# Modulation weights through the weight ring, and another row order of the second expert matrix

## The diff under test

The sixteen modulation blocks become chunks of the plan (`gm`), and SyncE loads them into the ring between the `w_in` chunks, as many after each of the twelve `gg`, `mr` and `mp` chunks as `GM_AFTER` says. GpSimd loads none. VectorE makes all sixteen products after the pooling work. ScalarE no longer waits for `gm_done` ahead of the `mp` jobs. In the expert stage, the second matrix is loaded with rows p and p + 128 of each 256-row block on partition p, where it was rows 2p and 2p + 1, and the four transposes of the activations read contiguous columns, where they read every second one.

```diff
--- before.py
+++ after.py
@@ -47,10 +47,8 @@
 OUT_SLOTS = [XC, XC + 1, ACC, ACC + 1]
 EARLY = [UT, UT + 1, WIN, WIN + 1, TMP, TMP + 1, TMP + 2, TMP + 3]
 WSLOTS = NSLOT
-RING_CHUNKS = 4 + 2 * HEADS + 4 + 12 + 1 + 8
-GM_SLOTS = [ROWS_AT, M2, XC, XC + 1]
-GM_AT = [0, 1, 0, 1, 0, 1, 0, 2, 3, 0, 2, 3, 0, 2, 3, 0]
-GM_EARLY = 7
+RING_CHUNKS = 4 + 2 * HEADS + 4 + 12 + 16 + 1 + 8
+GM_AFTER = [0, 0, 1, 1, 2, 2, 2, 2, 2, 2, 1, 1]
 
 
 ROWS1 = [("c", 8), ("c_ctx", 8), ("norm_pre_mix", 8), ("norm_post_mix", 8), ("norm_pre_ffn", 8),
@@ -73,8 +71,12 @@
     plan += [("xr", j, "A") for j in range(4)]
     for s in range(2 * HEADS):
         plan += [("lru", s, None), ("xr", s + 4, "A") if s < 4 else ("xp", s - 4, "A")]
-    for kind in ("gg", "mr", "mp"):
-        plan += [(kind, c, "A") for c in range(4)]
+    gm = 0
+    for n, kind in enumerate(("gg",) * 4 + ("mr",) * 4 + ("mp",) * 4):
+        plan += [(kind, n % 4, "A")]
+        for _ in range(GM_AFTER[n]):
+            plan += [("gm", gm, None)]
+            gm += 1
     plan += [("pw", g, "A") for g in range(4)]
     plan += [("rs", n, "A") for n in range(8)]
     plan += [("pp", c, "V") for c in range(4)]
@@ -220,7 +222,6 @@
         xres_landed, b2_landed = sem("xres_landed"), sem("b2_landed")
         w_used = sem("w_used")
         mod_landed = [sem(f"mod_landed{n}") for n in range(KT)]
-        gm_landed = [sem(f"gm_landed{q}") for q in range(4)]
         mod_used, mod_turned, gm_done, uT_act, uT_dve = (
             sem(n) for n in ("mod_used", "mod_turned", "gm_done", "uT_act", "uT_dve"))
         modrow_ready, coef_read, wo_landed, wo_done = (
@@ -258,7 +259,7 @@
         number, reads = {}, {"A": 0, "V": 0}
         read_at = []
         for kind, n, reader in plan:
-            if kind == "lru":
+            if kind in ("lru", "gm"):
                 continue
             number[kind, n] = len(read_at)
             reads[reader] += 1
@@ -277,7 +278,10 @@
         chunks, chunk_no = [], {}
         for kind, n, _ in plan:
             c = None
-            if kind == "xr" and n % 2 == 0:
+            if kind == "gm":
+                k, h = n // 2, n % 2
+                c = [(w_mod[k * P:(k + 1) * P, (h + 1) * CW:(h + 2) * CW].rearrange("p (a n) -> p a n", a=1), 0)]
+            elif kind == "xr" and n % 2 == 0:
                 c = [(cols(w_in, n // 2), 0)]
             elif kind == "lru":
                 h, d = n // 2, n % 2
@@ -305,6 +309,8 @@
             kind, m = next(key for key, c in chunk_no.items() if c == n)
             if kind == "lru":
                 return gates_done, m + 1
+            if kind == "gm":
+                return gm_done, m + 1
             if kind in ("xr", "pw"):
                 m += {"xr": 1, "pw": 3}[kind]
             return job_done, number[kind, m] + 1
@@ -328,7 +334,7 @@
             if c < 8:
                 return I["exp_w1"][0, ds(e, 1), c * P:(c + 1) * P, :].rearrange("a p (q n) -> p (a q) n", q=2)
             r = c % 4 * 256
-            return I["exp_w2"][0, ds(e, 1), r:r + 256, :].rearrange("a (p k) n -> p (a k) n", p=P)
+            return I["exp_w2"][0, ds(e, 1), r:r + 256, :].rearrange("a (k p) n -> p (a k) n", p=P)
 
         def load_vectors(eng, names):
 
@@ -456,15 +462,6 @@
             g.memset(xz[:, :, 0:PAD], 0.0)
             g.memset(xz[:, :, PAD + ROW:PROW], 0.0).then_inc(pads_ready, 1)
 
-            pool.wait_ge(mod_used, KT)
-            for n in range(16):
-                k, h, q = n // 2, n % 2, GM_AT[n]
-                if n == GM_EARLY:
-                    pool.wait_ge(lru_done, 2 * HEADS)
-                if q in GM_AT[:n]:
-                    pool.wait_ge(gm_done, max(m for m in range(n) if GM_AT[m] == q) + 1)
-                pool.dma_start(slot(GM_SLOTS[q]), w_mod[k * P:(k + 1) * P, (h + 1) * CW:(h + 2) * CW]).then_inc(gm_landed[q], 16)
-
             unit = ident[:, :].rearrange("p (q e) -> p e q", q=4)
 
             def bias_rows_of(e):
@@ -531,6 +528,8 @@
             pe.wait_ge(consts_ready, 1)
             pe.wait_ge(vecs_landed, 16 * 13)
             for kind, n, _ in plan:
+                if kind == "gm":
+                    continue
                 if kind == "lru":
                     h, d = n // 2, n % 2
                     w = arrive("lru", n)[:, 0:1024].rearrange("p (q k n) -> p q k n", q=2, k=2)
@@ -714,7 +713,7 @@
                 if first:
                     pe.wait_ge(items_ready, 1)
                 for j in range(4):
-                    turned = nc.tensor.transpose(psum[7][:, j * P:(j + 1) * P], actf[:, j // 2 * 256 + j % 2:j // 2 * 256 + 256:2], ident[:, :])
+                    turned = nc.tensor.transpose(psum[7][:, j * P:(j + 1) * P], actf[:, j * P:(j + 1) * P], ident[:, :])
                 turned.then_inc(actT_done, 1)
                 if not last:
                     turn_tokens(i + 1)
@@ -842,8 +841,6 @@
             a.activation(x1b[:, :], x1b[:, :], ACT.Gelu_apprx_tanh).then_inc(gelu_ready, 1)
 
             for kind, dst in (("mr", m1), ("mp", m2)):
-                if kind == "mp":
-                    act.wait_ge(gm_done, GM_EARLY)
                 for c in range(4):
                     b = job_of(kind, c)
                     a.activation(dst[:, c * 512:(c + 1) * 512], b[:, :], ACT.Tanh, scale=0.5).then_inc(read_act, 1)
@@ -1016,21 +1013,8 @@
                         link(ins)
                 ins.then_inc(conv_done, 1)
 
-            def mod_product(n):
-
-                k, h, q = n // 2, n % 2, GM_AT[n]
-                dve.wait_ge(gm_landed[q], 16 * GM_AT[:n + 1].count(q))
-                w, s_k = slot(GM_SLOTS[q]), sT[:, 32 * k:32 * k + 1]
-                if k == 0:
-                    v.tensor_scalar(acc[h], w, s_k, None, ALU.mult).then_inc(gm_done, 1)
-                else:
-                    dve.wait_ge(gm_done, n - 1)
-                    v.scalar_tensor_tensor(acc[h], w, s_k, acc[h], ALU.mult, ALU.add).then_inc(gm_done, 1)
-
             for j in range(4):
                 conv(j)
-                if j < 3:
-                    mod_product(j)
 
             for s in range(2 * HEADS):
                 h, d = s // 2, s % 2
@@ -1063,8 +1047,6 @@
                 dve.wait_ge(lru_done, s + 1)
                 if s < 4:
                     conv(s + 4)
-                else:
-                    mod_product(s - 1)
 
             pos = slotno[:, 0:ROW]
             for gi, w in enumerate((2, 4, 8, 16)):
@@ -1097,8 +1079,16 @@
                 v.tensor_tensor(xs, p[:, :, 8:72], xs, ALU.subtract).then_inc(pool_ready, 1)
                 dve.wait_ge(pool_ready, gi + 1)
 
-            for n in range(GM_EARLY, 16):
-                mod_product(n)
+            for n in range(16):
+                k, h = n // 2, n % 2
+                c = chunk_no["gm", n]
+                dve.wait_ge(ring_landed[c % RING], landed[c])
+                w, s_k = chunk_of("gm", n), sT[:, 32 * k:32 * k + 1]
+                if k == 0:
+                    v.tensor_scalar(acc[h], w, s_k, None, ALU.mult).then_inc(gm_done, 1)
+                else:
+                    dve.wait_ge(gm_done, n - 1)
+                    v.scalar_tensor_tensor(acc[h], w, s_k, acc[h], ALU.mult, ALU.add).then_inc(gm_done, 1)
 
             dve.wait_ge(gelu_ready, 1)
             v.tensor_tensor(x1b[:, :], vtokb[:, :], x1b[:, :], ALU.mult).then_inc(yrnn_ready, 1)
```

## The computation

```python
def modulate(u, shift, scale):
    return u * (1 + scale) + shift
...
def mixer(u, n_rows, h0_f, h0_b, w_in, conv_w, conv_b, wa, ba, wx, bx, lam,
          pool_w, pool_scale, w_rnn_proj, w_pool_proj, w_out):
    proj = u @ w_in
    x_rnn, g_rnn, x_pool, m_rnn, m_pool = jnp.split(
        proj, [D_RNN, 2 * D_RNN, 2 * D_RNN + D_POOL, 2 * D_RNN + D_POOL + D_MODEL], axis=-1)
    h_f, h_b = recurrent_states(x_rnn, conv_w, conv_b, wa, ba, wx, bx, lam, h0_f, h0_b)
    y_rnn = (h_f + h_b).astype(u.dtype) * jax.nn.gelu(g_rnn)
    y_pool = pool_mixer(x_pool, n_rows, pool_w, pool_scale)
    merged = jax.nn.sigmoid(m_rnn) * (y_rnn @ w_rnn_proj) + jax.nn.sigmoid(m_pool) * (y_pool @ w_pool_proj)
    return merged @ w_out, h_f, h_b

def moe(h, w_r, b_r, w1, b1, w2, b2):
    ...
    for e in range(N_EXPERTS):
        z = h @ w1[e] + b1[e]
        glu = jnp.minimum(z[:, :D_FF], SWIGLU_LIMIT)
        lin = jnp.clip(z[:, D_FF:], -SWIGLU_LIMIT, SWIGLU_LIMIT)
        act = glu * jax.nn.sigmoid(SWIGLU_ALPHA * glu) * (lin + 1)
        out = out + comb[:, e:e + 1] * (act @ w2[e] + b2[e])
    return out
...
        mod_lat = (jax.nn.silu(c) @ w_mod[l] + b_mod[l])[:, None, :]
        mod_ctx = jax.nn.silu(c_ctx) @ w_mod[l] + b_mod[l]
        sh1, sc1, g1, sh2, sc2, g2 = jnp.split(mod_lat, 6, axis=-1)
...
        x = x + g1 * rmsnorm(m_lat, norm_post_mix[l])
...
        v_lat = modulate(rmsnorm(x, norm_pre_ffn[l]), sh2, sc2).reshape(-1, d)
        f_lat = moe(v_lat, *moe_w).reshape(bsz, seq, d)
        x = x + g2 * rmsnorm(f_lat, norm_post_ffn[l])
    return x
```

## The kernel as it stood

| | |
|---|---|
| time, median of 3 runs | 1369.89 us (1368.9 to 1370.21) |
| time of the profiled execution | 1369.89 us |
| its span | 1368.1 us |
| TensorE (PE) busy | 1290.2 us (94%) |
| VectorE (DVE) busy | 347.7 us (25%) |
| ScalarE (ACT) busy | 215.9 us (16%) |
| bytes moved by DMA | 488.56 MB, mean 357 GB/s |
| chain that ended last | PE 53%, DMA 36% (expert weights 32%) |

### One profiled run, no edit

One profiled execution on the slowest core, in us unless ns is written; L12 is line 12 of the kernel. 1 busy time (PEld: TensorE's weight loads), 2 busy tenths in 40 slices (PEclk: granted clock), 3 DMA queues, 4 the chain that ended last, 5 costly groups with the idle time before them and its releaser, 6 DMA issues.

```text
span 1368.1 us, 13117 instructions
## 1 busy us (share of the span) xinstructions
PE 1290.2 (94%) x5600; PEld 556.4 (41%) x5600; DVE 347.7 (25%) x605; ACT 215.9 (16%) x357; POOL 27.9 (2%) x74
## 2 busy tenths in 40 slices
PE   4999999999889999999999999999999999999995
PEld 2445588777443333333333333233333323333331
DVE  2657687231331111121112111112111111211112
ACT  2157631110110100010001100001000000100001
POOL 2000001000000000000000000000000000000000
PEclk9999999999979999999999999999999999999998
DMA  9632569787359999999999999999999999999994
GB/s 350 234 102 90 192 224 386 245 329 307 128 208 374 421 421 421 421 422 421 420 421 421 420 422 421 421 422 421 421 422 421 421 421 421 421 422 421 421 421 168
DMA packets 100009, 488.56 MB, mean 357 GB/s; under 512 B 9104, under 2 KB 43088, under 8 KB 46192
## 3 DMA queue, kind: packets, MB, share of 16 engines
q1 hardware_dynamic: 95568, 468.40, 84.4%
q0 software_dynamic: 2848, 18.88, 3.6%
q10 hardware_dynamic: 1536, 0.46, 0.2%
HBM read 486.65 MB, written 1.05 MB: 356 GB/s over the span
## 4 chain that ended last, share of the span: by engine, by line
PE 53%; DMA 36%; ACT 4%; DVE 4%; SPq 2%; issue 1%; DVEq 0%; ACTq 0%
DMA arena<-in_exp_w 32%; PE bank L659 19%; PE bank L584 9%; PE bank L671 9%; DMA arena<-in_w_in 3%; PE bank L641 3%; PE bank L705 2%; PE bank L573 2%; PE bank L682 2%; PE bank L516 2%; SPq L355 1%; PE bank L546 1%; PE bank L717 1%; PE bank L649 1%; ACT arena L823 1%
## 5 line engine op out<-in xcount | busy, mean ns | idle before, releaser
L659 PE MATMUL bank<-arena,temps 128*64 128x512 f32 x2112 | 471.0, 595 | 25.8 <-DMA arena<-in_exp_w 25.8
L659 PEld LDWEIGHTS bank<-arena,temps 128*64 128x64 f32 x2112 | 147.3, 137 | 343.9 <-issue 262.4
L671 PE MATMUL bank<-arena,temps 128*64 128x512 f32 x1056 | 235.5, 599 | 0.6 <-DVE temps L1249 0.6
L1242 DVE TENSOR_SCALAR temps<-bank 128x512 f32<-128x512 f32 x33 | 22.8, 692 | 741.1 <-PE bank L659 741.1
L671 PEld LDWEIGHTS bank<-arena,temps 128*64 128x64 f32 x1056 | 73.1, 137 | 139.5 <-issue 133.5
L584 PE MATMUL bank<-arena 128*128 128x256 f32 x512 | 113.1, 383 | 3.3 <-DMA arena<-in_w_in 3.3
L897 ACT ACTIVATE temps<-temps 128x512 f32<-128x512 f32 x33 | 20.8, 629 | 551.7 <-DVE temps L1242 551.7
L584 PEld LDWEIGHTS bank<-arena 128*128 128x128 f32 x512 | 98.3, 192 | 19.1 <-issue 5.5
L641 PE MATMUL bank<-vtokb,hot 128*64 128x512 f32 x264 | 67.4, 633 | 0.8 <-DVE hot L1184 0.8
L682 PE MATMUL bank<-temps,hot 64*128 64x512 f32 x264 | 65.6, 615 | 0.8 <-ACT temps L903 0.8
L705 PE MATMUL bank<-b1r,bsel 128*64 128x512 f32 x264 | 62.3, 592 | 0.6 <-issue 0.6
(11 more groups left out here) (230 smaller groups left out, 805.1 us busy)
## 6 DMA issues: line engine op xcount, KB each, us to landing
arena<-in_exp_w SPq DMA_DIRECT2D x396, 1024.0 KB, 26.6
arena<-in_w_in SPq DMA_DIRECT2D x20, 1024.0 KB, 6.3
arena<-in_w_mod POOLq DMA_DIRECT2D x16, 1024.0 KB, 8.2
arena<-in_w_mod SPq DMA_DIRECT2D x8, 1024.0 KB, 15.8
arena<-in_w_pool_proj SPq DMA_DIRECT2D x4, 1024.0 KB, 5.1
arena<-in_w_rnn_proj SPq DMA_DIRECT2D x4, 1024.0 KB, 6.5
arena<-in_w_out SPq DMA_DIRECT2D x4, 1024.0 KB, 10.1
arena<-in_lru_wa SPq DMA_DIRECT2D x8, 256.0 KB, 3.3
```

What stands on the lines that cost most here:

```text
L659: last = mm(psum[4 + q][h * SLOTS:(h + 1) * SLOTS, :], xg[:, k // 4, k % 4, :], wslot[s][:, q, h * HALF:(h + 1) * HALF], start=False, stop ...
L671: last = mm(psum[6][h * SLOTS:(h + 1) * SLOTS, :], actT[:, k // 4, k % 4, :], wslot[s][:, kk, h * HALF:(h + 1) * HALF], start=(k == 0), st ...
L1242: v.tensor_scalar(glu, psum[4][:, :], LIMIT, None, ALU.min).then_inc(glu_ready, 1)
```

## Forecast, written ahead of the run

TensorE was taken to bound the projections from 171 to 266 us, and transfers the expert stage. The sum was 1370 + 18 (front) + 6 (second matrix in 4 KB pieces) = 1394 us, range 1378 to 1412.

## On the chip

Run time went up by 2.9%.

The change makes the kernel slower: 1408.98 us (1408.2 to 1411.38, 4 runs) against 1369.39 us, a ratio of 1.0291 with a 95% interval of [1.0273, 1.0309]. The profiled execution took 1408.91 us, its span is 1407.2 us. TensorE is busy 1294.5 us, 1290.2 before; the bytes are the same, in 116905 pieces (DMA packets) instead of 100009.

A forecast was written before the change was run, and what follows sets the result against it.

The forecast's parts named there:

- 18 for the front: Projections, 171 to 266 us: stall, shared transfers and broadcast rows, less the old wait, lose some 18 us.
- the old wait of 3.25: Projections before the change: TensorE's one wait for a weight chunk, 3.25 us, subtracted from the front's loss.
- 6 for the stream: Expert stage: second matrix in 4 KB pieces, estimated 2% on a third of the stream (328 us), 6 us.
- The chunk of the second `mr` job (mr1) would be held until VectorE had used the second block: Projections: mr1's chunk waits until about 215, lands about 223 behind two blocks; mr0 ended at 212.7, 11 us stall.
- Another 6 us over five jobs from sharing the transfers: Projections after mr1's stall: each job shares the ring with two blocks, 8.2 us transfer against 6.9 work; 6 us.
- 5 us from the broadcast rows: Projections: broadcast rows in the same queue behind mr3 add about 5 us.
- the 383 GB/s of the forecast: Projections: rate assumed for ring transfers, three chunks in 8.2 us.
- Matmuls after a stall would run as before it: Projections: jobs counted at 6.9 us of work throughout; no term for slower matmuls after a stall.
- All later work starts that much later: After the projections: the front's loss of some 18 us delays all later work by as much.
- The 4 KB pieces would slow the stream by 2% of a third, 6 us: Expert stage: second matrix's 8 KB rows split into 4 KB, 2% on 138 MB or 328 us, 6 us.
- The contiguous transposes count for nothing: Expert stage: transposes may be cheaper, but TensorE isn't the bound there, so nothing was counted.
- The way to the other side: Whole kernel: blocks land early, no stalls, old wait gone, 4 KB pieces free; about 1366 us; faster 0.06.

## Review

### Why the prediction was right about the direction, and short in two terms

The kernel became slower by 39.6 us (1369.39 to 1408.98), and the main cause is the ring. With the sixteen modulation blocks sent through the four weight slots and their products behind the pooling work, and nothing changed in the expert stage, the kernel took 1400.64 us, 31.1 more than before. With the second expert matrix in 4 KB pieces, and nothing else changed, it took 1377.26 us, 7.8 more. The forecast was 1394 us: 18 for the front (11, 6 and 5 less the old wait of 3.25, which is nearer 19) and 6 for the stream. The measured time lies near the upper end of the range of 1378 to 1412.

- *The chunk of the second `mr` job (mr1) would be held until VectorE had used the second block, and TensorE would stall by 11 us.* This was right in mechanism and size: the wait in the profile after is 11.85 us. The chunk is issued at 215.12 us, after the products at 212.61; before it was issued at 191.96, 20.7 us ahead of its use. With the pooling work left out of VectorE's program, the wait was 1.32 us and the projections were done 12.6 us sooner; with only an eighth of each block loaded it still was 8.63 us. So this wait comes from the late use of the blocks more than from their bytes.
- *Another 6 us over five jobs from sharing the transfers, and 5 us from the broadcast rows.* The kinds were right, the sum too small: the other three waits are 3.91, 9.20 and 3.89 us, 17.0 together. The 5 us for the rows were given without working; 3.67 MB at the 383 GB/s of the forecast are 9.6 us. The wait of 9.20 us stands ahead of the first job whose chunk was issued behind the rows (243.77 us, after the rows and two blocks). With the rows issued later that wait vanished, smaller ones came up behind it, and the projections were done 6.2 us sooner. With the blocks cut to an eighth the two waits of 3.9 us vanished and the large one stayed, at 6.93 us: 10.1 of the 17.0 us went with the blocks' bytes, for which 6 had been charged.
- *Matmuls after a stall would run as before it* (assumed, not said). This was a term missing from the sum. The same 416 instructions took 97.8 us outside the waits instead of 91.7, 6.1 us more: after the wait of 11.85 us the granted clock is 0.50 for 3.5 us, after the three others 0.67, 0.50 and 0.65. The trace of before had it already: after its one wait of 3.25 us the clock is 0.63 over 3.5 us, so the job behind it was done 12.0 us after the one ahead (252.41 - 240.38, ScalarE's reads), where 6.9 is the rule, and the wait of 3.25 us cost about 5. Waits of 28.85 - 3.25 = 25.6 us and 6.1 us of slower matmuls make up the 31.8 us by which the projections end later; 5.6 of the 6.1 are the clock, by an estimate from the granted clocks.
- *All later work starts that much later.* This held up to the expert stage: from the end of the projections to the first expert product 128.8 us passed in both kernels. With the ring part alone the projections ended 34.1 us later in the profiled execution, and the expert stage gave 3.3 of them back (970.0 us against 973.3).
- *The 4 KB pieces would slow the stream by 2% of a third, 6 us.* The direction held, the size was 7.8 us alone and 8.3 on top of the ring (1408.98 - 1400.64). Single profiles spread more: in the expert stage the pieces cost 5.2 us with the old front (978.5 against 973.3) and 10.6 with the late one (980.6 against 970.0). The rate from 900 to 1300 us is 421 GB/s with pieces of 8 KB and 417 with 4 KB, whichever way the front goes. There are 16896 more pieces; 7.8 us on 16 DMA engines is 7.4 ns for each. The Trainium skill, "DMA: Bandwidth & Descriptors", section "Why small descriptors are slow (HBM only)", has a fixed cost of about 3 cycles for each packet, which moves 32 bytes a cycle; with each piece taken for a packet, that is an estimate of 1.2% on 328 us, or 3.8 us. The medians show twice as much. Whether it is the size of a piece or that the two rows of a partition now lie 512 KB apart wasn't tried apart.
- *The contiguous transposes count for nothing.* This held: their matmuls fell from 313 to 287 ns on average, some 3 us over all items, and the kernel with only the two edits to the second matrix was still slower than before.

The way to the other side, blocks that land ahead of their use and no stalls, then 1366 us, did not come about: the chunk of mr1 was issued 2.4 us after TensorE was free for it.

Another explanation, that three megabytes in a job of 6.9 us are simply too much for the queue, is right in part. It doesn't explain the wait ahead of mr1, most of which (8.63 of 11.85 us) stays when an eighth of the blocks' bytes are loaded. But with that eighth the projections ended 17.8 us sooner (1.4 of it was won ahead of them), and with all of them the DMA share in the kernel after is 0.88 from 212.7 to 297.8 us, behind a share of 0.39 from 171.1 to 212.7 (0.71 before): transfers that were made early now crowd behind VectorE's first products. There is a gap in between, a share of 0.01 from 231.8 to 234.4 us. VectorE was done with its two blocks in the ring by 231.8 us, but SyncE loads in order, and its next load waited for the slot of mr1, whose job ended at 233.7. Late use accounts for 12.6 us, the blocks' bytes for 17.8 and the rows for 6.2, each measured alone. Together that is 36.6, more than the 31.8 us lost, so they overlap. How the 31.8 us splits among them, and what two of them taken away together give, was not run.

The Trainium skill, "DMA: Bandwidth & Descriptors", section "Rules for kernel authors", says that spreading transfers over issuing engines doesn't help bandwidth. Here it was not bandwidth that GpSimd's queue gave: its waits on VectorE held only its own four slots, while SyncE's chunks ran four jobs ahead. No run here changes the number of queues by itself.

### What to carry to other kernels

The depth of a ring counts in time of the engine that must not wait: four slots were 27.6 us of lead while every chunk was TensorE's, and about one job when two of three chunks belonged to VectorE. Before a stream joins a ring, look up in the trace when its consumer first comes to it (here 212.6 us) and when the other consumer's chunk is issued and needed (215.1 and 212.7). Count the bytes that crowd behind that time, and look for bulk transfers in the same queue that the old lead had hidden; here cutting the blocks to an eighth of their bytes gave 17.8 us back, and moving the rows 6.2. Where a stream is bound by transfers, rows that lie together are worth keeping in one piece (7.8 us here).

### What the runs showed of the hardware that was not expected

A wait cost TensorE more than its length: after waits of 3.25 and 11.85 us the granted clock of the next 3.5 us was 0.63 and 0.50, and the matmuls of the projections took 6.1 us longer with four waits than with one. And halving the pieces of a third of the stream from 8 to 4 KB, with the two rows of a partition further apart, took it from 421 to 417 GB/s.
